# GpSimd waits for both halves of the first h_hi before it makes the low parts of the first weights

### Which function is being tuned?

```python
def hybrid_layer(x, c, g_pre, g_post, w_ada, b_ada, w_in, ...):
    shift, scale, gate = jnp.split(jax.nn.silu(c) @ w_ada + b_ada, 3, axis=-1)
    h = rms_norm(x, g_pre) * (1.0 + scale[:, None, :]) + shift[:, None, :]
    proj = h @ w_in                       # (512, 1024) @ (1024, IN_WIDTH), float32
    ...
    y = jnp.concatenate([y_fox, y_nsa], axis=-1) @ w_out
    return x + gate[:, None, :] * rms_norm(y, g_post)
```

### What does the change do?

One wait is added to GpSimd's program, ahead of the loop that makes the low parts of the first seven chunks of weights. The semaphore `h_hi_done` is raised once by ScalarE for its half of the first chunk's `h_hi` and once by VectorE for the other half, so the wait ends when both are written. Nothing else is changed.

```diff
                 pool.wait_ge(swapped, 4 * i + 4)
                 pool.tensor_tensor(t_swap[:, i, :], t_swap[:, i, :], cs[:, 1, :], ALU.mult).then_inc(sin_done, 1)
 
+            pool.wait_ge(h_hi_done, 2)
             for n in range(7):
                 low(n)
             pool.wait_ge(var_done, NT + 1)
```

### What did one profiled run look like?

How to read it: one execution, slowest core, us unless ns; L and a number is a source line. 1 busy time by engine, 2 the same in 40 slices (tenths; PEclk the granted TensorE clock), 3 DMA queues, 4 the chain that set the end, 5 groups by cost and what they waited for, 6 DMA issues and landing times.

```text
span 170.6 us, 3187 instructions; the slowest of 8 cores (167.4 to 170.6 us)
## 1 busy us (share of the span) xinstructions
PE 162.2 (95%) x1239; PEld 117.6 (69%) x1239; DVE 89.7 (53%) x189; ACT 64.3 (38%) x129; POOL 51.4 (30%) x44
## 2 busy tenths in 40 slices
PE   6999499999999999999999999999999999999990
PEld 6975456667766875468899888677787875556650
DVE  1332925574466458967751025896893477005312
ACT  3220503333043128722431254459837242135020
POOL 3003443264540503799943050323343000000001
PEclk9999879999999999999999999999999999999999
DMA  5999999999999993699988185033943998996001
GB/s 159 237 305 309 359 341 325 300 311 324 304 309 329 326 326 113 165 284 289 357 196 208 64 327 169 0 125 123 311 145 104 256 243 278 365 320 265 6 0 63
DMA packets 15135, 39.83 MB, mean 233 GB/s; under 512 B 3088, under 2 KB 3600, under 8 KB 15120
## 3 DMA queue, kind: packets, MB, share of 16 engines
q1 hardware_dynamic: 14832, 39.51, 73.4%
q10 hardware_dynamic: 288, 0.11, 0.3%
HBM read 39.35 MB, written 0.26 MB: 232 GB/s over the span
## 4 chain that ended last, share of the span: by engine, by line
PE 71%; issue 22%; DVE 3%; POOL 2%; ACT 1%; POOLq 0%; ACTq 0%
PE bank L888 14%; PE bank L890 12%; PE bank L889 12%; PE bank L938 6%; PE bank L912 5%; PE bank L1031 4%; PE bank L991 3%; PE bank L1080 2%; PE bank L995 2%; PE bank L1215 2%; PE bank L1000 2%; PE bank L1189 2%; PE bank L943 1%; PE bank L1234 1%; DVE h_hi L601 1%
## 5 line engine op out<-in xcount | busy, mean ns | idle before, releaser
L343 POOL TENSOR_TENSOR w_lo<-raw,w_hi 128x768 fp32r<-128x768 f32 (+2 forms) x24 | 39.0, 1634 | 51.1 <-ACT w_hi L387 51.0
L888 PE MATMUL bank<-w_hi,h_hi 128*128 128x264 f32 (+1 forms) x64 | 23.0, 359 | 0.0
L888 PE MATMUL bank<-h_hi,w_hi 128*128 128x512 f32 x52 | 21.7, 416 | 0.0
L889 PE MATMUL bank<-w_lo,h_hi 128*128 128x264 f32 (+1 forms) x64 | 21.6, 337 | 0.0
L890 PE MATMUL bank<-w_hi,h_lo 128*128 128x264 f32 (+1 forms) x64 | 21.5, 337 | 0.0
L387 ACT ACTIVATE w_hi<-raw 128x768 fp32r<-128x768 f32 (+2 forms) x24 | 16.4, 695 | 12.1 <-DMA raw<-in_w 7.6
L890 PE MATMUL bank<-h_hi,w_lo 128*128 128x512 f32 x52 | 20.4, 393 | 0.0
L889 PE MATMUL bank<-h_lo,w_hi 128*128 128x512 f32 x52 | 20.4, 392 | 0.0
L395 ACT ACTIVATE h_hi<-xT,shift,amul 128x512 fp32r<-128x512 f32 (+1 forms) x8 | 6.3, 789 | 26.7 <-DVE amul L593 26.7
L1031 PE MATMUL bank<-raw,h_own 128*64 128x512 f32 x64 | 16.0, 607 | 0.0
L497 ACT ACTIVATE pT<-bank 128x512 f32<-128x512 f32 x12 | 7.2, 596 | 18.1 <-PE bank L1215 18.1
(11 more groups left out here) (205 smaller groups left out, 259.4 us busy)
## 6 DMA issues: line engine op xcount, KB each, us to landing
raw<-in_ada SPq DMA_DIRECT2D x16, 512.0 KB, 12.7
raw<-in_wq SPq DMA_DIRECT2D x8, 512.0 KB, 13.3
raw<-in_gate SPq DMA_DIRECT2D x8, 512.0 KB, 4.2
raw<-in_wz SPq DMA_DIRECT2D x8, 512.0 KB, 7.7
raw<-in_wo SPq DMA_DIRECT2D x8, 512.0 KB, 11.4
raw<-in_w SPq DMA_DIRECT2D x8, 384.0 KB, 11.8
raw<-in_w2nd SPq DMA_DIRECT2D x8, 260.0 KB, 9.1
raw<-in_fv SPq DMA_DIRECT2D x8, 256.0 KB, 5.0
```

The source lines that it names most:

```text
L343: pool.tensor_tensor(w_lo[:, s, 0:w], raw[:, UNIT[u] % NRAW, 0:w], w_hi[:, s, 0:w].bitcast(F32), ALU.subtract).then_inc(split_done, 1)
L888: pe.matmul(dst, l_hi, r_hi, start=start, stop=False)
L889: pe.matmul(dst, l_hi, r_lo, start=False, stop=False)
```

### How fast was the old version?

| | |
|---|---|
| time, median of 3 runs | 173.32 us (172.56 to 173.98) |
| time of the profiled execution | 172.37 us |
| span of its slowest core, core 5 | 170.6 us |
| spans of its 8 cores | 167.4 to 170.6 us |
| TensorE busy, of the span of core 5 | 162.2 us (95%) |
| VectorE, ScalarE, GpSimd busy | 89.7, 64.3, 51.4 us |
| the longest wait of TensorE after 14 us (core 5): L991 for L601 | 2.1 us |

### What was expected?

TensorE sets the end, idle 2.15 us on core 5 awaiting VectorE's half of the first h_hi. Core 3 would become slowest at 20.2 + 148.7 = 168.9 us; 1.8 us off the median gives 171.5 us, between 170.4 and 172.8.

### What happened to the run time?

New time over old: 0.9949, so faster.

| | before | after |
|---|---|---|
| time, median of 20 executions each | 172.84 us | 171.65 us |
| ratio after/before, 95% interval | | 0.9949 (0.9925 to 0.9972) |
| profiled execution: its time, span of its slowest core | 172.37, 170.6 us | 171.75, 169.8 us |
| spans of the 8 cores in it | 167.4 to 170.6 us | 167.9 to 169.8 us |

The ratio is a gain of 0.5%, 0.9 us of 172.84; the two medians lie 1.2 us apart. The time lies close to the 171.5 us that was forecast; the forecast gain was 1.8 us, from the 173.32 us then known.

A forecast was written before the change was run, and what follows sets the result against it.

The forecast's parts named there:

- The hold-off: First h_hi, core 5: GpSimd's first subtraction holds off VectorE's half, 2.04 us against ScalarE's 0.60; TensorE could start 1.4 us earlier.
- What is won at the start reaches the end: From the six matmuls' start to the span's end core 3 needs 148.7 us, so an earlier start should shorten the span.
- The low weights: GpSimd's low weights come up to 2 us later, still ahead of their matmuls behind the six and 16 small ones.
- The strongest way to the other side: Held-off h_lo and normalisation delay the next modulation copy and second chunk's h_hi by 1.80 us; time about 175.1 us.
- taking the 1.8 us of one execution off the median: Last step: the median before is about 1 us above the profiled execution; 1.8 us off it gives 171.5 us.
- Its sum: Slowest core after is core 3: 20.2 + 148.7 = 168.9 us, 1.7 us under the 170.6 us of before.
- faster by over 1%: Whole kernel's time: chance 0.53, against 0.43 for within 1% and 0.04 for slower by over 1%.
- the start 1.0 us earlier: Core 3, first six matmuls: ScalarE's half ends at 20.11, so the start moves from 21.16 to about 20.2 us.

### Why was the prediction right in its mechanism and too large in the gain?

**The hold-off was read rightly.** The forecast took VectorE's 2.04 us for its half of the first `h_hi`, against 0.60 us on ScalarE, for time in which GpSimd's 1.80 us subtraction kept it from its data. After the change the half took 0.41 us on all eight cores. With the half given to ScalarE and GpSimd as early as before, the kernel gained as much (ratio 0.9959, 0.9917 to 1.0002); with a GpSimd wait that puts the subtraction just ahead of VectorE's half, the half took 1.81 us on five cores and the kernel became slower (1.0101, 1.0038 to 1.0163). Held-off halves end 0.14 to 0.16 us behind the end of GpSimd's instruction. The Trainium skill's page "SBUF — State Buffer", section "Who interferes with whom", states that VectorE, in its modes that use two port pairs, contends with GpSimd for a shared pair: whichever issues first holds it for its whole instruction, and the other fully blocks. The traces agree on the blocking by those 0.14 to 0.16 us. On the order they differ by the starts they record: VectorE's half began 0.04 to 0.09 us ahead on three cores and was held off all the same. That ports are the reason, and which mode the half runs in, no run here shows.

**What is won at the start reaches the end.** From the start of the first chunk's six `w_hi*h_hi` matmuls to the end of the span the cores needed 148.7 to 148.8 us before and 148.7 to 149.3 after, save where the clock was lost. The low weights, which the forecast had up to 2 us later but in time, were: on the slowest core they ended at 22.63 us and their matmuls began at 23.41 without a wait for them. The strongest way to the other side, that the held-off `h_lo` delays the second chunk and the time becomes 175.1 us, did not come: `h_lo` took 2.2 to 2.4 us in place of 0.69 (1.88 on one core before), but the copy of the next modulation behind it (23.71 to 24.12 us on the slowest core) ended before its transposes at 24.45, which stand behind four of the `w_lo` matmuls.

**The step that failed: taking the 1.8 us of one execution off the median.** The forecast worked out the gain for a slowest core that was held off in full and had lost its clock, and took that for the usual slowest core. Its sum gave 1.7 us; it took off 1.8 without a reason. The change gained 0.9 us (0.5 to 1.3) by the ratio and 1.2 by the medians, 0.5% where faster by over 1% had been thought the likeliest. That the time was met within 0.2 us is in part luck: the forecast started from the median of three executions, 173.32 us, which is 0.5 us above that of twenty, and this made up for most of the gain that was missing.

The main cause of the measured gain is that VectorE's half is no longer held off, so that TensorE no longer idles for up to 2.15 us ahead of the first matmuls but for 0.77 to 1.19 us. Most of it seems to come through the clock; this is argued from sorted executions, not shown. After 1.92 to 2.15 us of idle time some cores had about half the granted clock for some 3 us and ended 1.5 us later. Three sets of executions of the kernel before had a core with a mean clock of 0.990 or less in 9 of 18, 4 of 9 and 21 of 29 cases and took 172.67, 172.53 and 172.55 us on average then, but 171.30, 171.64 and 171.44 us otherwise; executions of the changed kernel had one in 0 of 19 and 1 of 10, and took 171.6 us on average. So the executions of before without a lost clock, 22 of 56, were about as fast as the changed kernel, and the gain lies in the others. These had the longest waits as well as the lost clock, so the sorting does not part the two. That the clock alone can cost as much was shown by taking the four small matmuls that fill TensorE's wait ahead of the first `h_hi` out of the changed kernel: VectorE's half stayed at 0.41 us, five of eight cores lost clock after 1.66 us of idle time and needed 1.5 us more from the start of those matmuls to the end, and the kernel took 172.87 us against 171.62.

**What was too large for the start.** On core 3 the forecast had the start 1.0 us earlier and the core then the slowest, at 168.9 us. Held-off cores do start 0.2 to 1.4 us later than they could, but the slowest core is picked by the input too: in the profiled execution after the change it was at 169.8 us, on a core that had waited 1.14 us for modulation weights from the DMA. The mean span of all cores fell by 0.5 us (168.91 to 168.37 where both ran in one session).

**What stays open.** How much the earlier start adds on the slowest core. The kernel before with five more such matmuls, which keeps the late start and takes the long idle time away, took 171.99 us against 172.25 of before and 171.62 of the change, and the intervals tell it apart from neither. Seven of its ten executions, with no lost clock, took 171.54 us, as the changed kernel did, which speaks for the clock; three lost clock in a place that no profile shows, with a mean of 173.04. A long wait can also come back with the change, where the weights arrive late: on one core of another chip TensorE idled 2.00 us, as `w_hi` was made only then, and had 0.72 of its clock over the next 3 us. On that chip, where the clock fell later in the program under every kernel profiled, the change brought nothing (1.0002, 0.9964 to 1.0039).

### What carries over to other kernels?

Where a short VectorE instruction on the path of TensorE takes several times what its neighbours of the same size take, look at what GpSimd does in the same stretch, and move that to a place where VectorE's result is not awaited. Price an idle time of TensorE not only by its length but also by the clock behind it, from the windows of several cores. Before a gain read from one slowest core is taken off the median, ask in how many executions the slowest core is one of that kind.

### What was not expected of the hardware?

In one execution of the changed kernel without its four small matmuls, the same idle time of 1.66 us, behind the same work, cost clock on five cores and left it on two others, and 2.15 us left it on a third; in the kernel before 2.11 us left it on core 0 and 2.15 us cost it on core 5. VectorE's half began 0.09 us ahead of GpSimd's subtraction by the records and was held off all the same (18.15 and 18.24 us, core 5 before); with 0.17 us and more it was not. On the chip of one session the granted clock fell to 0.84 to 0.86 of full speed on average over stretches of 5 to 12 us in which TensorE was busy throughout (one core of the changed kernel, 28 to 38 and 70 to 82 us). The change showed no gain there (1.0002), but 0.9949 in the first comparison and 0.9961 on the chip of another session.
